# Weight halves of a split-precision decoder trunk: the low half written over the raw tile, both halves four buffers deep, prepared two tiles ahead of TensorE

**Trace summary.** How to read it: one execution, slowest core, us unless ns; L and a number is a source line. 1 busy time by engine, 2 the same in 40 slices (tenths; PEclk the granted TensorE clock), 3 DMA queues, 4 the chain that set the end, 5 groups by cost and what they waited for, 6 DMA issues and landing times.

```text
span 2204.4 us, 31459 instructions
## 1 busy us (share of the span) xinstructions
PE 2090.2 (95%) x11734; PEld 1782.6 (81%) x11734; DVE 1382.8 (63%) x1528; ACT 936.6 (42%) x1126; POOL 1063.7 (48%) x360
## 2 busy tenths in 40 slices
PE   6999988988999999999999999999999999999997
PEld 5788867877788888788888888888888888888886
DVE  7469876667555545585633337877777777744454
ACT  4354434443444444454433444444444444433332
POOL 3455455433444544445455442355555555555553
PEclk9999999989999999999999999999999999999999
DMA  5444544335455545554555444555555555565553
GB/s 206 147 158 160 174 153 164 129 115 175 153 173 178 180 168 176 210 172 172 179 184 173 152 153 150 212 173 183 179 173 185 174 177 185 171 229 177 186 190 115
DMA packets 53209, 378.20 MB, mean 172 GB/s; under 512 B 6160, under 2 KB 6416, under 8 KB 8464
## 3 DMA queue, kind: packets, MB, share of 16 engines
q1 hardware_dynamic: 50688, 365.71, 48.4%
q10 hardware_dynamic: 2448, 11.48, 1.3%
HBM read 372.98 MB, written 4.19 MB: 171 GB/s over the span
## 4 chain that ended last, share of the span: by engine, by line
PE 40%; issue 29%; POOL 18%; DVE 9%; ACT 3%; POOLq 0%; DMA 0%; DVEq 0%; ACTq 0%
PE acc L1382 23%; POOL w_lo L336 18%; PE acc L1383 12%; DVE w_lo L826 3%; ACT w_hi L408 2%; PE m L1461 1%; PE m L1790 1%; PE m L1766 1%; ACT probs L459 1%; DVE da_w L961 0%; DVE diag L856 0%; DVE x_weighted_split L1136 0%; PE m L1484 0%; PE m L1586 0%; DVE row_max L945 0%
## 5 line engine op out<-in xcount | busy, mean ns | idle before, releaser
L336 POOL TENSOR_TENSOR w_lo<-raw,w_hi 128x768 fp32r<-128x768 f32 (+3 forms) x346 | 1055.9, 3053 | 1107.6 <-ACT w_hi L408 1107.5
L1382 PE MATMUL acc<-x_split,w_hi 128*128 128x512 f32 x3344 | 1200.8, 402 | 35.5 <-DVE w_lo L826 19.4
L1383 PE MATMUL acc<-x_split,w_lo 128*128 128x256 f32 x3344 | 939.0, 281 | 0.0
L826 DVE TENSOR_TENSOR w_lo<-raw,w_hi 128x1280 fp32r<-128x1280 f32 (+3 forms) x346 | 575.6, 1664 | 373.6 <-ACT w_hi L408 370.1
L1382 PEld LDWEIGHTS acc<-x_split,w_hi 128*128 128x128 f32 x3344 | 631.9, 189 | 211.4 <-issue 56.3
L408 ACT ACTIVATE w_hi<-raw 128x2048 fp32r<-128x2048 f32 x346 | 660.8, 1911 | 109.0 <-PE acc L1383 102.0
L1383 PEld LDWEIGHTS acc<-x_split,w_lo 128*128 128x128 f32 x3344 | 634.9, 190 | 0.5 <-issue 0.3
L418 ACT ACTIVATE evac_half<-acc 128x256 f32<-128x256 f32 x358 | 136.0, 384 | 942.8 <-PE acc L1383 939.7
L1382 PE MATMUL acc<-mem_split,w_hi 128*128 128x512 f32 x768 | 275.0, 402 | 1.8 <-DVE mem_split L1264 0.7
L1382 PE MATMUL acc<-ffn_split,w_hi 128*128 128x512 f32 x704 | 249.9, 399 | 0.4 <-POOL w_lo L336 0.4
L1383 PE MATMUL acc<-mem_split,w_lo 128*128 128x256 f32 x768 | 215.0, 280 | 0.0
(11 more groups left out here) (294 smaller groups left out, 1509.2 us busy)
## 6 DMA issues: line engine op xcount, KB each, us to landing
raw<-in_w_fi SPq DMA_DIRECT2D x88, 1024.0 KB, 4.9
raw<-in_w_gate_b SPq DMA_DIRECT2D x60, 1024.0 KB, 4.9
raw<-in_w_start SPq DMA_DIRECT2D x54, 1024.0 KB, 5.0
raw<-in_w_fo SPq DMA_DIRECT2D x44, 1024.0 KB, 4.9
raw<-in_w_kv SPq DMA_DIRECT2D x32, 1024.0 KB, 4.9
raw<-in_w_gate_a SPq DMA_DIRECT2D x16, 1024.0 KB, 4.9
raw<-in_w_out SPq DMA_DIRECT2D x16, 1024.0 KB, 4.9
raw<-in_w_q SPq DMA_DIRECT2D x16, 1024.0 KB, 4.9
```

Of the source, the lines that this page charges most:

```text
L336: pool.tensor_tensor(w_lo(n)[:, b:TB], RAW[:, rs, b:TB], w_hi(n)[:, b:TB].bitcast(F32), ALU.subtract).then_inc(lo_pool, 1)
L826: dve.tensor_tensor(w_lo(n)[:, 0:b], RAW[:, rs, 0:b], w_hi(n)[:, 0:b].bitcast(F32), ALU.subtract).then_inc(lo_dve, 1)
L1382: pe.matmul(acc[bank][:], w_hi(n)[:, c], x, start=start, stop=False)
L1383: return pe.matmul(acc[bank][:, 0:S], w_lo(n)[:, c], x[:, 0:S], start=False, stop=stop)
```

**Old kernel.**

- median of the runs: 2203.86 us (3 runs, 2201.33 to 2205.67)
- span of the profiled execution (first to last instruction): 2204.4 us
- PE busy: 2090.2 us, 95%
- DVE, POOL, ACT busy: 1382.8, 1063.7, 936.6 us
- mean granted clock of PE: 0.986 of full speed
- DMA: 378.20 MB, mean 172 GB/s

**Computes.**

```
h = RMSNorm(x)
mix = h @ w_in                       # four token mixers read 46 slices of 128 columns
y_b = mixer_b(mix)  (b = 0..3)       # gated recurrence, differential attention, sparse attention, gMLP
x += (sum_b sigmoid(h @ w_gate_b) * (y_b @ w_branch_b)) @ w_out
x += CrossAttn(RMSNorm(x), RMSNorm(mem))       # w_q, w_kv, w_o, 256 memory tokens
x += (silu(h2 @ w_gate) * (h2 @ w_up)) @ w_down  # h2 = RMSNorm(x), hidden width 5632
out = RMSNorm(x)
```

**Patch.** WLO now lies at the address of RAW: W_lo of tile t is written over the raw tile, in slot t % 4. WHI has four slots (32 to 64 KB), the slot is t % 4 as well, and the third slots are gone. `slot_of`, `last_user` and `ahead` are gone too. `hi(t)` no longer waits for PE: it waits for raw tile t alone, and that tile is loaded only when PE is done with tile t-4, which had the same slots. Every step t now prepares tile t+2 (AHEAD = 2). Since slots are now chosen by t % 4, PE's loop over gb takes 20 tiles (3 turns for 6) and fo is written out on PE without a loop. `load`, `dve_blocks` and the place of `hi` and `lo` in a step are unchanged.

```diff
+AHEAD = 2
...
         RAW = sb("raw", 0, [P, RAWS, TB, P])
-        WHI = sb("w_hi", 32, [P, 2, TB, P], F32R)
-        WLO = sb("w_lo", 48, [P, 2, TB, P], F32R)
+        WLO = sb("w_lo", 0, [P, RAWS, TB, P], F32R)
+        WHI = sb("w_hi", 32, [P, RAWS, TB, P], F32R)
...
-        WHI3 = sb("w_hi3", 112, [P, TB, P], F32R)
-        WLO3 = sb("w_lo3", 120, [P, TB, P], F32R)
...
         def w_hi(n):
-            k = slot_of(n[2]) if known(n) else n[2] % 2
-            return WHI3[:] if k == 2 else WHI[:, k]
+            return WHI[:, n[2] % RAWS]
 
         def w_lo(n):
-            k = slot_of(n[2]) if known(n) else n[2] % 2
-            return WLO3[:] if k == 2 else WLO[:, k]
+            return WLO[:, n[2] % RAWS]
...
                 act.wait_ge(raw_full[rs], quarter(n) * 16 + 16)
-
-                if not known(n):
-                    act.wait_ge(mm_done, val(n, -1))
-                elif last_user(n[2]) is not None:
-                    act.wait_ge(mm_done, last_user(n[2]) + 1)
                 act.activation(w_hi(n), RAW[:, rs], ACT.Copy).then_inc(hi_done, 1)
...
                     for u in range(4):
-                        hi((i, 4, first + skip + u + 1))
+                        hi((i, 4, first + skip + u + AHEAD))
                         half((i, 4, first + skip + u), (i, 4, g0 + skip + u))
...
             def start_step(t):
-                for u in ahead(t) if t else ():
-                    hi(at(u))
+                hi(at(t + AHEAD))
...
-            with pe.Fori(0, 6) as i:
-                for j in range(2):
+            with pe.Fori(0, 3) as i:
+                for j in range(4):
...
-            with pe.Fori(0, 2) as i:
-                for blk in range(n // 2 * TB):
-                    tile, g = (i, n // 2, first + blk // TB), (i, DC // 2, g0 + blk // FC)
+            for blk in range(n * TB):
+                tile, g = at(first + blk // TB), at(g0 + blk // FC)
```

More of the change, by code:

```diff
@@ L343, in steps @@
                     for u in range(4):
-                        lo((i, 4, first + skip + u + 1))
+                        lo((i, 4, first + skip + u + AHEAD))
             def scale(name, n):
@@ L378, in _ @@
             for t in range(4):
-                lo(at(first + t + 1))
+                lo(at(first + t + AHEAD))
                 if t == 0:
@@ L383, in _ @@
             steps("fo", drop=4)
-            for t in range(N_TILES - 3, N_TILES):
+            for t in range(N_TILES - 4 + AHEAD, N_TILES):
                 lo(at(t))
@@ L644, in _ @@
             for j in range(n):
-                hi(at(first + j + 1))
+                hi(at(first + j + AHEAD))
                 if j == 0:
@@ L677, in _ @@
                 if k:
-                    hi(at(first + k + 1))
+                    hi(at(first + k + AHEAD))
                 if k == 3:
@@ L727, in _ @@
                         xa_out(h)
-            hi(at(first + n + 1))
+            hi(at(first + n + AHEAD))
             xa_out(2)
@@ L783, in _ @@
             for t in range(n):
-                if t < n - 1:
-                    hi(at(first + t + 1))
+                if t < n - AHEAD:
+                    hi(at(first + t + AHEAD))
                 if t == 0:
@@ L1150, in start_step @@
             def start_step(t):
-                for u in ahead(t) if t else ():
-                    lo(at(u))
+                lo(at(t + AHEAD))
                 if 1 <= t <= 4:
@@ L1204, in _ @@
             for j in range(n):
-                lo(at(first + j + 1))
+                lo(at(first + j + AHEAD))
                 if j:
@@ L1212, in _ @@
                     for b in range(4):
[L1213 removed]
+                        lo((i, 20, first + 5 * j + b + AHEAD))
                         if b == 0:
@@ L1226, in _ @@
                 if k:
-                    lo(at(first + k + 1))
+                    lo(at(first + k + AHEAD))
                 for name, k0, tmp, dst in (("nm", 3, NV, MS), ("n1", n, NQB, XS)):
@@ L1277, in _ @@
                     xa_out(h)
-            lo(at(first + n + 1))
+            lo(at(first + n + AHEAD))
             xa_out(2)
```

59 lines of the change are left out of this document (29 added, 30 removed).

**Predicted.** PE was taken as the bound, stalling at about every second tile for late W_lo. Gains of 61.5 us, plus 2, minus 2 for the first steps, less 2 for spacing and 2.5 for other waits, gave 57: 2147 us, range 2128 to 2168.

**Effect.** The edit saved 3.0% of the run time.

The changed kernel takes 2138.36 us (median of 4 runs, 2132.27 to 2143.21) against 2203.81 us for the kernel before (4 runs); the ratio is 0.9697, 95% interval 0.9675 to 0.9720. That is 65 us less. The forecast was 2147 us, range 2128 to 2168. The profiled execution after is one of 2142.19 us, with a span of 2140.4; that of the kernel before had a span of 2204.4. Gains by stretch are differences of these two spans, 64.0 us in all.

A forecast was written before the change was run, and what follows sets the result against it.

The forecast's parts named there:

- The chain without slack: From half through hi and W_lo to PE's start: 5.66 us against 5.55 to 5.65 us of matmuls per tile.
- gb, 24 us: Stretch 560 to 900 us: nearly all the loss is late W_lo; 24 of 24.8 us gained.
- kv, 6 us: Stretch 1000 to 1190 us: 6 of 8.9 us gained; small matmuls and norm waits stay.
- q and xo, 4 us: Stretch 1190 to 1410 us: 4 of 36.1 us gained; most of the loss is attention's matmuls, which stay.
- fi 21.5 and fo 3.5 us: Stretches 1410 to 1925 and 1925 to 2185 us: 21.5 of 23.6 and 3.5 of 4.1 us gained.
- wo, 2.5 us: Stretch 900 to 1000 us: 2.5 of 7.0 us gained; small matmuls and norm waits stay.
- The first steps, -2 us: Before step 1: one more hi and lo delays the ACT and DVE circle by 0 to 3.8 us; loss 2.
- The loads: Raw-tile loads in every step: slack before hi falls from 6.6 to 1.0 us, at zero cost.
- The slow spacing for all: Rival, chance 0.13: without stalls every run settles at 0.3533 us a pair; 8 us less gain, 2155 us.
- More than I count: Rival, chance 0.08: fast spacing in most runs, or a full gain in the first steps; 2130 us.
- Absorption by DVE: Rival, chance 0.10: DVE's in-order work per tile paces fi and gb instead; half the gain lost, 2175 us.
- the slower kernel by W_lo's place: Rival, chance 0.04: PE's W_lo reads suffer beside loads into the same 32 KB; 2228 us at 15 ns a pair.

The follow-up runs named there:

- e1: Changed kernel (four slots, no wait of hi for PE), but every hi and lo placed with the lead of the kernel before; 2200.03 us, ratio 0.9981.
- e5: Kernel before with W_lo shared 8 blocks to DVE and 8 to POOL, not 10 and 6, in most tiles; 2246.79 us, ratio 1.0202.
- e6: Changed kernel with W_lo shared 8 blocks to DVE and 8 to POOL, as in e5; 2144.78 us, ratio 0.9729.
- e11: The code of e3 unchanged, run again on the chip beside the single-break runs; 2135.11 us, ratio 0.9674.
- e2: Kernel before with W_lo written over the raw tile (with the changed PE loops over gb and fo), lead as before; 2206.05 us, ratio 1.0002.
- e3: Changed kernel with a lead of one tile in steps 1 to 4, and of two from step 5 on; 2129.96 us, ratio 0.9655.
- e8: Kernel of e3 plus an unused one-column matmul on PE at the head of each of 21 loop turns over fi; 2151.82 us, ratio 0.9760.
- e7: Kernel of e3 plus an unused one-column matmul on PE at the head of each of three loop turns over gb; 2130.56 us, ratio 0.9672.
- e10: Kernel of e3 plus one single unused one-column matmul on PE ahead of fo; 2137.98 us, ratio 0.9704.

**Why the prediction was right, and where it was off.**

- *The chain without slack.* It was the cause. e1 (no lead, little gain) and e5 with e6 (W_lo later, felt only before) show it. I had said that PE's waits for w_lo would be gone behind tile 70, POOL's share of the chain near zero, and a W_lo matmul at 280 ns. All three are so. The removed wait and the deeper buffers, which I had put at nothing, give the 4 us of e1.
- *The sum.* Stalls gave 56 us where I had 61.5 and deducted 2.5 for other waits. The spacing gave 11 where I had deducted 2, and the part up to gate_b lost 2.8 where I had zero. The size came out as near as it did because these errors offset each other, and that part is luck.
- *gb, 24 us:* measured 23.8. The stalls gave 26.4, and the slow spacing took 2.8 of it back.
- *kv, 6 us:* measured 6.3; *q and xo, 4 us:* 4.1. Both are partly luck: the stalls gave 4.8 and 1.5, the spacing 2.0 each.
- *fi 21.5 and fo 3.5 us:* measured 25.5 and 7.7. The stalls were as forecast, 20.6 and 3.5. The term that was mis-sized is the pair spacing. I deducted 2 us for a drift to 0.3515; fi and fo came out at 0.3467, which gives 1408 x 0.0039 = 5.5 and 704 x 0.0052 = 3.7 us over the 0.3506 and 0.3519 that they had before. With fi and fo slow, as in e11, these two gains turn into losses.
- *wo, 2.5 us:* measured -0.4. Its stalls stayed, 8.0 us for 7.4. What they are wasn't taken apart, and e1 and e2 don't separate it.
- *The first steps, -2 us:* by the loads tile 6 ended 3.4 us later than in the kernel before (80.7 for 77.3). The 2 us of gain from tiles 6 to 14 came: at the end of tile 14 only 0.9 us of the loss was left. Up to gate_b the loss is 2.8 all the same, because tiles 17 to 50, which I had at zero, took 2.7 us more at a granted clock of 0.94 for 0.95 (e3). By the rows of step 0 the norm work started 2.9 us later. The mechanism was another than I wrote: POOL's two pieces in a row held up two small DVE operations, while DVE's additional `lo` took 0.82 us alone. The rule of the Trainium skill in the forecast ("SBUF — State Buffer", exclusion for a whole instruction) gave 3.3 us for this place and was nearer than my 2.
- *The loads.* One us of slack for `hi` was enough. In fo ACT does wait for raw tiles now (84.6 us in 27 waits, at most 5.3), but it has little else to do there, and PE never waits for it.
- *Rivals.* The slow spacing for all (2155) did not come about, though gb had it, and fi with fo can have it, as e11 shows. More than I count (2130, fast spacing in most runs) is half of what happened: fast in kv, xo, fi and fo. Absorption by DVE, no effect, and the slower kernel by W_lo's place were excluded by e6, e1 with e5, and e2.
- *One step was set up loosely.* I subtracted 0.5 us as if the span were an execution's time. The profiled executions after were 1.8 us longer than their spans (2142.19 for 2140.4), so executions must be compared with executions; it was too small to matter.

**What to carry to other kernels.**

When an operand is prepared in pieces by other engines, add up the time from the event that starts the preparation to the consumer's start. If it comes out near the consumer's period, look for the lead, not for buffers or for the wait itself; buffers only make the lead possible, and a raw tile that is consumed once can give up its own memory for the result. Take a new lead up behind the prologue if there the preparing engines and not the consumer set the pace.

**What the runs showed of the hardware that was not expected.**

- A stream of fp32r matmul pairs (512 and 256 columns, fresh weights for each) has two steady spacings, 0.3467 and 0.3533 us, at the same granted clock of 1.00. An undisturbed stream keeps the one it began with for up to 2087 pairs (some 730 us). In identical code both occur (gb slow in e3, fast in e11; fi and fo fast in e3, slow in e11). A one-column matmul between two pairs can switch it (e8, every turn) but need not (e7's third turn, e10). The break costs 0.22 to 0.23 us.
- It may be what makes single executions of the kernels without stalls spread more: e10 had 2124.58 to 2145.09 us in 5 runs (1.0%), the kernel before 2200.04 to 2209.29 beside it in 9 (0.4%), where stalls at every second tile mix the two spacings (0.3504 to 0.3519 on average by stretch). This isn't shown: e7 had 2129.60 to 2134.95 in 4 runs, and only the profiled executions tell their spacings. 5400 pairs x 6.6 ns = 36 us is the most it could be worth.
- Two small DVE operations, 0.43 and 0.16 us long in the kernel before, took 3.41 and 3.13 us beside two POOL pieces of 3.2 and 3.4 us, each until the end of one piece. The forecast had the rule; that operations as small as these pay it in full was not expected.
- The same code, tiles 17 to 50 with their mixers, ran at a granted clock of 0.97 in some executions (218.5 us) and of 0.94 in others (223.7 us).
